# Decoder step: output projection and first eight FFN units run over two token parts

## What was changed

The output projection and the first eight FFN units run twice, once for each half of the tokens (260 columns): all eight units for the first half, then all eight for the second. The split weights of those units stay in free slots of `acts` between the two passes (`held`). ScalarE and VectorE evacuate, square, sum and normalize each half apart; the order in which they take this work and the weight splits is written out by hand. In the first eight FFN units the second norm's factor is applied ahead of the product instead of behind it, and so it is dropped from the loop over the later units as well, whose sigmoid reads PSUM directly. The table for Ln is loaded by a small activation ahead of its use, and the transposes of the new `x` are moved into the second pass of the FFN units. The slots of the hidden activations (`HD`) are swapped to make room. The later parts change only in counts of semaphores. The diff is cut; the loops of ScalarE, VectorE and TensorE over this stage are shown.

```diff
+        with nc.sbuf_tensor("acts_below", [P, 40, T], F32), nc.sbuf_tensor("acts_f32", [P, 24, T], F32) as acts_f32:
+            pass
         acts = sb("acts", [P, 64, T], F32R)
...
-        XN, OA, GB, MG, HN, HD = (0, 8), (16, 24), (32, 40), (48, 56), (0, 8), (16, 16 + FT)
+        XN, OA, GB, MG, HN, HD = (0, 8), (16, 24), (32, 40), (48, 56), (0, 8), (40, 18)
...
+        def span(hf):
+            return slice(hf * TH, (hf + 1) * TH)
+
+        def half(par, hf):
+            return pp[par][:, hf, 0:TH]
...
+        WO_AT = {2: 16, 3: 20, 4: 24, 5: 28, 6: 32, 7: 36}
+        WF_AT = {0: 44, 3: 22, 4: 26, 5: 30, 6: 34, 7: 60}
+
+        def held(slot, low):
+            flat = acts[:, slot:slot + 4].rearrange("p a t -> p (a t)")
+            return flat[:, low * 2 * T:low * 2 * T + D].rearrange("p (k n) -> p k n", n=P)
+
+        def weights_of(table, n):
+            if n not in table:
+                b = n if table is WO_AT else n - 1
+                return wh[:, b], wl[:, b]
+            return held(table[n], 0), held(table[n], 1)
...
+        def scratch(slot, hf):
+            return acts_f32[:, slot - 40, span(hf)]
+
+        SQ_AT, HN_AT, GU_AT, FS_AT, FM_AT, FH_AT = 40, 42, 48, 56, 57, 58
...
+            def prep_held(u, n, table):
+
+                eng.wait_ge(E(f"raw_in{n % 4}"), 16 * (u // 4 + 1))
+                act(weights_of(table, n)[0], raw[:, n % 4], AF.Copy).then_inc(E("hi_ready"), 1)
...
+            def load_log():
+                act(rt[:, 2 * NB - 1:2 * NB], eps[:], AF.Ln)
+
...
-                ch.then_wait(act(halves(X(x)), pr[:, :, 0:TH], AF.Ln, bias=eps[:, 0:1], scale=1.0 / D))
-                act(X(x), X(x), AF.Exp, scale=-0.5).then_inc(E("n_rs"), 1)
+                ch.then_wait(act(X(x)[:, span(hf)], pr[:, hf, 0:TH], AF.Ln, bias=eps[:, 0:1], scale=1.0 / D))
+                act(X(x)[:, span(hf)], X(x)[:, span(hf)], AF.Exp, scale=-0.5).then_inc(E("n_rs"), 1)
 
 
...
+            UO, UF = 4 * G_OUT, 4 * G_FFI
+
+            def out_done(n, hf):
+
+                eng.wait_ge(*((E("unit_done"), UO + n + 1) if hf else (E("out_first"), n + 1)))
+                if KT * hf + n >= 2:
+                    eng.wait_ge(E("d_acc"), KT * hf + n - 1)
+                act(X(n % 2)[:, span(hf)], half(n % 2, hf), AF.Square).then_inc(E("a_osq"), 1)
+                act(U(n)[:, span(hf)], half(n % 2, hf), AF.Copy, scale=PRM(R_MPOST + n))\
+                    .then_inc(posted(n) if hf else E("out_free"), 1)
+
+            def square_of_x1(j, hf):
+                eng.wait_ge(E("d_x1"), KT * hf + j + 1)
+                if KT * hf + j >= 2:
+                    eng.wait_ge(E("d_facc"), KT * hf + j - 1)
+                act(scratch(SQ_AT + j % 2, hf), U(j)[:, span(hf)], AF.Square).then_inc(E("n_sq"), 1)
+
+            def ffn_high(j, hf):
+                eng.wait_ge(E("d_hn"), KT * hf + j + 1)
+                act(hi_of(HN, j)[:, span(hf)], scratch(HN_AT + j % 2, hf), AF.Copy).then_inc(E("a_nhi"), 1)
+
+            def keep_first(n):
+                eng.wait_ge(E("ffn_first"), n + 1)
+                act(scratch(GU_AT + n, 0), half(n % 2, 0), AF.Copy).then_inc(E("ffn_free"), 1)
+
             eng.wait_ge(E("d_mlo"), KT)
-            for i in range(Q_OUT):
-                for s in range(4):
-                    u = i * 4 + 4 * G_OUT + s
-                    eng.wait_ge(E("unit_done"), u + 1)
-                    eng.wait_ge(E("d_acc"), i * 4 + s - 1 if s else i * 4)
-                    act(halves(X(s % 2)), proj(s % 2), AF.Square).then_inc(E("a_osq"), 1)
-                    act(halves(U(4 * i + s)), proj(s % 2), AF.Copy,
-                        scale=PRM(i * 4 + (R_MPOST + s))).then_inc(posted(s), 1)
-                    prep(u + 2, (s + 2) % 4)
-            inverse_rms(0, 0)
+            eng.wait_ge(E("unit_done"), UO - 2)
+            prep_held(UO + 2, 2, WO_AT)
+            prep_held(UO + 3, 3, WO_AT)
+            for n in range(KT):
+                out_done(n, 0)
+                if n < 4:
+                    if n == 1:
+                        eng.wait_ge(E("unit_done"), UO)
+                    prep_held(UO + n + 4, n + 4, WO_AT)
+                if n == 6:
+                    prep_held(UF, 0, WF_AT)
+
+            load_log()
+            inverse_rms(0, 0, 0)
+            out_done(0, 1)
+            for j in range(KT):
+                square_of_x1(j, 0)
+                if j == 1:
+                    out_done(1, 1)
+                if j == 2:
+                    prep_held(UF + 1, 1, WF_AT)
+                if j == 3:
+                    out_done(2, 1)
+                if j == 4:
+                    prep_held(UF + 2, 2, WF_AT)
+                if j == 5:
+                    out_done(3, 1)
+            load_log()
+            out_done(4, 1)
+            inverse_rms(1, 1, 0)
+            prep_held(UF + 3, 3, WF_AT)
+            for j in range(KT):
+                ffn_high(j, 0)
+                if j == 0:
+                    out_done(5, 1)
+                if j == 2:
+                    prep_held(UF + 4, 4, WF_AT)
+                if j == 3:
+                    out_done(6, 1)
+                if j == 5:
+                    prep_held(UF + 5, 5, WF_AT)
+
+            out_done(7, 1)
+            load_log()
+            inverse_rms(2, 0, 1)
+            keep_first(0)
+            prep_held(UF + 6, 6, WF_AT)
+            for j in range(KT):
+                square_of_x1(j, 1)
+                if j == 0:
+                    keep_first(1)
+                if j == 2:
+                    keep_first(2)
+                    prep_held(UF + 7, 7, WF_AT)
+                if j == 5:
+                    keep_first(3)
+            load_log()
+            keep_first(4)
+            inverse_rms(3, 1, 1)
+            for j in range(KT):
+                ffn_high(j, 1)
+                if j in (0, 3):
+                    keep_first(5 + j // 3)
+            keep_first(7)
 
             def turned_x1(j):
                 eng.wait_ge(E("p_x1t"), j + 1)
                 act(U(8 + j, TP), (PO, PM)[j % 2], AF.Copy).then_inc(E("a_x1t"), 1)
 
-            for j in range(KT):
-                eng.wait_ge(E("d_x1"), j + 1)
-                act(hi_of(HN, j), U(j), AF.Copy, scale=PRM(R_FPRE + j)).then_inc(E("a_nhi"), 1)
-                if j:
-                    eng.wait_ge(E("d_facc"), j)
-                act(X(1), U(j), AF.Square).then_inc(E("n_sq"), 1)
-                if j:
-                    turned_x1(j - 1)
-            prep(4 * G_FFI + 2, 2)
-            inverse_rms(1, 0)
+            for p in range(KT // 2):
+                eng.wait_ge(E("ffn_free"), 2 * p + 1)
+                if p:
+                    turned_x1(2 * p - 1)
+                    eng.wait_ge(posted(0), 2 * G_FFI + p)
+                act(scratch(FS_AT, 0), scratch(GU_AT + 2 * p, 0), AF.Sigmoid)
+                eng.wait_ge(E("unit_done"), UF + 2 * p + 1)
+                act(scratch(FS_AT, 1), half(0, 1), AF.Sigmoid).then_inc(E("a_sgate"), 1)
+                turned_x1(2 * p)
+                if p in (1, 2):
+                    u = UF + KT + p - 1
+                    eng.wait_ge(E(f"raw_in{u % 4}"), 16 * (u // 4 + 1))
+                    eng.wait_ge(E("unit_done"), UF + p + 1)
+                    act(wh[:, p - 1], raw[:, p - 1], AF.Copy).then_inc(E("hi_ready"), 1)
+                eng.wait_ge(posted(1), 2 * G_FFI + p + 1)
+                act(hi_of(HD, p), acts_f32[:, FH_AT - 40], AF.Copy).then_inc(E("a_hhi"), 1)
             turned_x1(KT - 1)
...
+            with eng.Fori(2, Q_FFI) as i:
                 u0 = i * 4 + 4 * G_FFI
...
                     prep(u0 + 2 * jj + 2, (2 * jj + 2) % 4)
-                    eng.wait_ge(E("d_slr"), j)
-                    eng.wait_ge(posted(0), j + 2 * G_FFI + 1)
-                    act(U(1), U(0), AF.Sigmoid).then_inc(E("a_sgate"), 1)
+                    eng.wait_ge(E("unit_done"), u0 + 2 * jj + 1)
+                    eng.wait_ge(posted(0), j + 2 * G_FFI)
+                    act(halves(U(1)), proj(0), AF.Sigmoid).then_inc(E("a_sgate"), 1)
                     prep(u0 + 2 * jj + 3, (2 * jj + 3) % 4)
                     eng.wait_ge(posted(1), j + 2 * G_FFI + 1)
                     act(hi_of(HD, j), U(3), AF.Copy).then_inc(E("a_hhi"), 1)
...
-            for i in range(Q_OUT):
-                for s in range(4):
-                    add_square(4 * i + s, s % 2, 2, 4 * i + s)
-                    prep(i * 4 + 4 * G_OUT + s + 2, (s + 2) % 4)
+            UO, UF = 4 * G_OUT, 4 * G_FFI
+
+            def prep_held(u, n, table):
+
+                hi, lo = weights_of(table, n)
+                eng.wait_ge(E("hi_ready"), u + 1)
+                tt(lo, raw[:, n % 4], hi.bitcast(F32), SUB).then_inc(E("lo_ready"), 1)
+
+            def sum_squares(n, hf):
+
+                eng.wait_ge(E("a_osq"), KT * hf + n + 1)
+                acc, x = X(2)[:, span(hf)], X(n % 2)[:, span(hf)]
+                if n == 0:
+                    cp(acc, x).then_inc(E("d_acc"), 1)
+                else:
```

(243 more changed lines are left out.)

## The computation

```python
def _rmsnorm(x, g):
    xf = x.astype(jnp.float32)
    y = xf * lax.rsqrt(jnp.mean(xf * xf, axis=-1, keepdims=True) + EPS) * g.astype(jnp.float32)
    return y.astype(x.dtype)
...
    merged = jax.nn.sigmoid(ga) * out_a + jax.nn.sigmoid(gb) * out_b
    x = x + _rmsnorm(merged @ w_o, n_mix_post)

    hn = _rmsnorm(x, n_ffn_pre)
    gate, up = jnp.split(hn @ w_fi, 2, axis=-1)
    x = x + _rmsnorm((jax.nn.silu(gate) * up) @ w_fo, n_ffn_post)
```

## The kernel as it stood

| what | value |
|---|---|
| time, median of 3 runs | 1094.26 us (1091.63 to 1094.43) |
| profiled execution, own time | 1095.17 us |
| profiled execution, span | 1093.4 us |
| TensorE matmul busy | 1050.9 us, 96% |
| VectorE busy | 574.3 us, 53% |
| ScalarE busy | 434.6 us, 40% |
| DMA, mean over the span | 92 GB/s |
| granted TensorE clock, mean | 0.99 |

### Its profile

The page is one execution under the profiler, slowest core; times in us unless marked ns, Lnnn a source line. Parts: engine busy times, 40 slices in busy tenths (PEclk is TensorE's granted clock), DMA queues, the critical chain, the costliest instruction groups (busy, mean ns, idle before and its releaser), DMA issues.

```text
span 1093.4 us, 21673 instructions
## 1 busy us (share of the span) xinstructions
PE 1050.9 (96%) x8542; PEld 1034.9 (95%) x8542; DVE 574.3 (53%) x1031; ACT 434.6 (40%) x588; POOL 2.9 (0%) x9
## 2 busy tenths in 40 slices
PE   4899999999999999999999999699999999999997
PEld 3899999999998899999999998699999999999997
DVE  2666657656665888833333233764545454522223
ACT  5434424443542888722222234643232323222222
POOL 0000000000000000000000000000000000000000
PEclk9999999999998999999999999899999999999999
DMA  5533322322332233233323343033323332233322
GB/s 156 163 90 99 98 69 87 98 79 77 98 108 61 69 86 86 78 96 96 96 79 94 96 155 104 20 97 96 96 81 92 96 95 80 65 93 94 94 77 78
DMA packets 182881, 100.36 MB, mean 92 GB/s; under 512 B 3709, under 2 KB 181378, under 8 KB 182594
## 3 DMA queue, kind: packets, MB, share of 16 engines
q1 hardware_dynamic: 164898, 90.87, 27.9%
q10 hardware_dynamic: 17792, 8.91, 2.7%
q0 software_dynamic: 160, 0.15, 0.0%
HBM read 90.79 MB, written 9.13 MB: 91 GB/s over the span
## 4 chain that ended last, share of the span: by engine, by line
PE 91%; DVE 3%; ACT 2%; issue 1%; DMA 1%; SPq 1%; DVEq 0%; ACTq 0%
PE proj L1201 79%; PE pr L1300 5%; PE pi L1349 1%; DMA raw<-in_w_in 1%; PE pr L1354 1%; PE pr L1323 1%; PE pi L1331 1%; PE pi L1392 1%; PE pr L1392 1%; PE pi L1337 0%; ACT wh L333 0%; SPq L241 0%; DVE tmp L1100 0%; DVE acts L1088 0%; DVE raw L1180 0%
## 5 line engine op out<-in xcount | busy, mean ns | idle before, releaser
L1201 PE MATMUL proj<-acts,wh 128*128 128x260 f32 x4928 | 809.2, 286 | 15.8 <-DVE acts L1088 9.2
L1201 PEld LDWEIGHTS proj<-acts,wh 128*128 128x128 f32 x4928 | 681.7, 190 | 20.9 <-DVE acts L1088 10.8
L1201 PE MATMUL proj<-acts,wl 128*128 128x260 f32 x2464 | 498.2, 284 | 0.0
L1201 PEld LDWEIGHTS proj<-acts,wl 128*128 128x128 f32 x2464 | 381.7, 189 | 0.0
L695 DVE TENSOR_TENSOR wl<-raw,wh 128x1024 fp32r<-128x1024 f32 (+2 forms) x164 | 190.9, 1164 | 277.1 <-ACT wh L333 277.0
L333 ACT ACTIVATE wh<-raw 128x1024 fp32r<-128x1024 f32 (+2 forms) x164 | 165.9, 1012 | 359.1 <-PE proj L1201 350.2
L1300 PE MATMUL pr<-tmp 128*128 128x64 f32 (+1 forms) x512 | 65.8, 271 | 2.1 <-DVE tmp L925 2.1
L1300 PEld LDWEIGHTS pr<-tmp 128*128 128x128 f32 x512 | 62.4, 191 | 2.9 <-DVE tmp L925 2.3
L783 DVE TENSOR_TENSOR tmp<-tmp 128x256 f32<-128x256 f32 x56 | 23.7, 423 | 24.5 <-PE pr L1300 24.4
L651 ACT ACTIVATE acts<-tmp 128x520 f32 (+1 forms) x21 | 13.4, 640 | 42.4 <-DVE tmp L1148 42.4
L648 ACT ACTIVATE tmp<-tmp 128x520 f32<-128x520 f32 x21 | 13.5, 642 | 40.0 <-DVE tmp L1139 40.0
(11 more groups left out here) (240 smaller groups left out, 712.1 us busy)
## 6 DMA issues: line engine op xcount, KB each, us to landing
raw<-in_w_in SPq DMA_DIRECT2D x64, 512.0 KB, 4.0
raw<-in_w_ffn_in SPq DMA_DIRECT2D x44, 512.0 KB, 3.7
raw<-in_w_ffn_out SPq DMA_DIRECT2D x16, 384.0 KB, 3.0
raw<-in_w_ffn_out SPq DMA_DIRECT2D x16, 320.0 KB, 2.8
tmp<-in_state_hgrn ACTq DMA_DIRECT2D x8, 512.0 KB, 4.1
out<-tmp ACTq DMA_DIRECT2D x8, 512.0 KB, 3.2
raw<-in_w_branch_a SPq DMA_DIRECT2D x8, 512.0 KB, 3.5
raw<-in_w_branch_b SPq DMA_DIRECT2D x8, 512.0 KB, 3.5
```

Source lines behind the costliest of these rows:

```text
L1201: o = mm(pp[par][:, hf, 0:TH], w, x[:, hf * TH:(hf + 1) * TH], start=start and n == 0, stop=stop and n == 2)
```

## Timing with the edit

The edit saved 1.2% of the run time.

The changed kernel took 1081.60 us (median of 4 runs, 1080.43 to 1083.95) beside 1094.35 us for the kernel before (4 runs, 1091.63 to 1098.58): 12.75 us less, ratio 0.9884 with a 95% interval of 0.9861 to 0.9908. The profiled execution has a span of 1078.7 us (own time 1080.43 us), TensorE busy 1043.1 us or 97%.

What follows compares the result with a forecast made beforehand. TensorE was taken to set the time except at the joint between output projection and FFN. Taking off 15 us of waiting and adding 6 that remain gave 1094.3 - 15 + 6 = 1085.3, say 1085 us, between 1080.5 and 1091.5.

Steps and rivals of the forecast that it cites:

- about 15 us of waiting: Between output projection and FFN: of 31.97 us, about 15 us in which TensorE waits for first norm and new x.
- 23.6 us of cover: Projection's second pass: eight half units of about 2.95 us each keep TensorE busy, with no matmul or weight load added.
- a chain of about 21 us: One half's Ln and Exp, new x, second factor, two weight splits and first normalized block, to run behind the cover.
- 6 were expected to remain as waits: Waits left after the change: about 1.5 us at projection start, 3 in first FFN half unit, 1.5 over later joints.
- The 1.5 us at the start of the projection: Expected remaining wait at the projection's start, about 1.5 us, where the third split waits for the last merged block.
- The 3 us expected in the first FFN half unit: Expected remaining wait, about 3 us, where the second half's sum waits behind ScalarE's eight rounding copies.
- Ln and Exp: 4 us predicted: First part of a half's chain: Ln and Exp, about 4 us with a 1.28 us table load.
- 10 us predicted: Part of a half's chain: eight blocks of new x at three VectorE operations of 0.42 us, 10 us.
- The 1.5 us for later joints: Expected remaining waits of 1.5 us in all, spread over the joints after the first FFN half unit.
- The strongest way to the other side: ScalarE, stuck behind a late weight or x block, holds back evacuations, 3 us at each of six joints: 1095 to 1098 us.

## Looking back

### Why the prediction was right

**The cause.** Before the change TensorE had nothing to do between output projection and FFN while ScalarE and VectorE formed a norm and the new x, and then went through the first two FFN units at VectorE's pace. The change made the kernel 12.75 us faster (1094.35 to 1081.60 us) because this work of one token half now runs while TensorE multiplies the other half. Two runs show it, each with the same work in another order: with the first half's norm and new x held back until the projection had ended the kernel took 1103.69 us, and with the second half's held back until the first FFN pass had ended 1103.66 us. Each was 22 us above the changed kernel and each slower than the kernel before.

**What was taken away.** The prediction counted the stretch from the last projection unit to the first unhindered FFN unit, 32 us, took the work off it and found about 15 us of waiting. The waits that the trace names there add to 11.8 us (7.1 us for the first block, 2.1 for the following ones, 1.4 for the sum, 1.2 for a PSUM tile). Another 1.3 us is the lower clock: the first 12 FFN matmuls took from 689.39 to 692.15 us, 2.76 us, where 12 take 1.44 us later on. How much of that reached the end is to be seen in the timelines of TensorE and VectorE in the kernel before:

```profile
692.15 0.82 PE L1441 MATMUL pi<-ident,tmp 128*128 128x128 f32 x4
...
694.24 0.60 PE L1441 MATMUL pi<-ident,tmp 128*128 128x128 f32 x4
695.07 0.76 PE L1201 MATMUL proj<-acts,wh 128*128 128x260 f32 x4 [0.23 <-DVE acts L1088]
```

```profile
694.26 0.76 DVE L1088 SCALAR_TENSOR_TENSOR acts<-tmp,prm,acts 128x520 fp32r<-128x520 f32 x1 [0.61 <-ACT acts L624]
```

The late transposes held back ScalarE and through it VectorE by 0.61 us, once; from then on TensorE waited for VectorE, block by block. So at most some 0.6 us of the gain is the clock's, and the rest is the dependence itself. The step holds. About 2 us of the 15 are in neither figure, and TensorE's timeline shows where most of them lie: a set of transposes holds up the matmuls behind it by 0.36 us (707.12 to 707.48), but lasts 0.60 us where nothing follows (694.24 to 694.84), and a wait is counted only from that end. Six sets with a wait behind them and the first sum (1.15 us beside 0.88) make 1.7 us by these rows.

**The cover.** The prediction set 23.6 us of cover (eight half units of the projection's second pass) against a chain of about 21 us (norm, new x, second norm and first normalized block of one half). In the trace of the changed kernel the projection's first pass ends at 656.75 us and the first normalized block is ready at 676.92, a chain of 20.2 us, and TensorE comes to that block only near 680.4 us (six k-tiles of 0.36 us before it stops for the sum at 682.6). At the second joint, between the two FFN passes, the last normalized block was ready at 707.50 us and wanted near 708.3 (two k-tiles behind the transposes at 707.54). The Trainium skill, "TensorE: Matmul & The Clock Gate", section "What's actually happening", says that the array gets 1.2 GHz when it has been idle and 2.4 GHz when busy. The trace agrees: 0.50 was granted behind the 19.5 us in which TensorE did one sum, in the run with the first half's work held back, where matmuls then started every 0.22 us, and 1.00 in every window of the changed kernel's stage.

**What was left.** This is the term that was mis-sized: of the 15 us, 6 were expected to remain as waits, and 2.1 us remained. The 1.5 us at the start of the projection came as 1.30 us, for the reason given: ScalarE prepares two splits behind the last merged block before it frees the first PSUM tile.

```profile
639.25 0.39 PE L1395 MATMUL proj<-acts 128*128 128x260 f32 x1 [1.30 <-ACT tmp L648]
...
683.52 0.71 PE L1405 MATMUL pr<-extra,ones 128*128 128x260 f32 x2 [0.80 <-DVE extra L1202]
```

(TensorE's timeline of the changed kernel.) The 3 us expected in the first FFN half unit, for the second half's sum of squares, came as 0.80 us. The mechanism was right: ScalarE squares the last projection block right behind its eighth rounding copy. But it turned from the copies to that square at 682.64 us, 25.9 us behind the first pass, and a wait of 3 us would have needed that turn about 2.2 us later. The two large terms of that chain were sized well (Ln and Exp: 4 us predicted, 657.55 to 661.15 us measured, with two table loads in it; new x with its squares and three sums of the second half: 10 us predicted, 661.18 to 671.39 us measured); the 3 us was a round figure beside them and not their difference from the cover. The wait is the difference of two spans of some 26 us, so an error of 8% in one is 2.1 us of wait. The 1.5 us for later joints was 0. So a gain of 9 us was expected and 12.75 measured; the 1081.60 us lie inside the stated range of 1080.5 to 1091.5, but only 1.1 us above its lower end. The sum closes: 13.3 us gained in the traces and 2.1 us left make 15.4, beside the 15 counted.

**The strongest way to the other side** was ScalarE stuck behind a late weight block. It did wait once for one, and nothing followed (ScalarE's timeline of the changed kernel):

```profile
644.31 1.06 ACT L367 ACTIVATE acts<-raw 128x1024 fp32r<-128x1024 f32 x1 [1.11 <-DMA raw<-in_w_out]
```

**What carried little or none of the gain.** Loading the Ln table early in the kernel before took 0.9 us off it, counted in one execution of each from the small transposes ahead of the output projection to the end (ratio 0.9992, 0.9977 to 1.0007, so unclear in the runs). Its removal from the changed kernel added 0.6 us on the same count (1083.05 us). The later FFN loop became shorter on VectorE and gained nothing. These rows of TensorE's timelines are the first matmuls of the ninth FFN unit, before and after:

```profile
746.50 0.64 PE L1201 MATMUL proj<-acts,wh 128*128 128x260 f32 x4
```

```profile
731.87 0.64 PE L1366 MATMUL proj<-acts,wh 128*128 128x260 f32 x4
```

From there to the end it is 1093.4 - 746.50 = 346.9 us before and 1078.7 - 731.87 = 346.8 us after, so practically all of the 13.3 us lie in the output projection and the first eight FFN units. What the second norm's factor, moved ahead of the product, is worth inside that stretch was not tried alone; both kernels with one half's work held back have it too, and both are slower than the kernel before.

### What to carry to other kernels

Where a norm over all output blocks stands between two matmul stages, run both stages over two halves of the tokens and let the norm of one half run under the matmuls of the other: on TensorE the halves are free if each product was already issued for both of them. Write down for each half how long its chain on the other engines is and how long the cover is; here it was 20.2 us under about 23.6 at the first joint, and losing either cover made the kernel slower than it was without the split, because the bare chain of a half (21 to 22 us with its slow start) is longer than the 15 us of waiting that it replaced. When engines take a hand-written order, look for the short job that a matmul waits for (a square, a sum) behind a long run of other work, and ask what slack that run has. Here the 0.80 us of waiting had such a cause, but to take the square ahead of the last rounding copy was not tried, and it could have gained little: the eighth block was ready at 683.80 us, and without the wait TensorE would have wanted it at about 683.6 (684.43 less 0.80).

### What the runs showed of the hardware

The table load that is placed automatically in front of an activation did not wait for that activation's input: without the loads by hand it started 0.02 us behind the previous ScalarE instruction, at 661.26 us, and the sum that the Ln reads began on TensorE only at 661.72. So an early load by hand gained only what of the automatic load ran on behind the input's arrival, and only where it came earlier than the automatic one. In the kernel before, put into an idle stretch ahead of other work, it gained 0.84 of 1.28 us: the automatic load ran from 681.91 to 683.19 us, and the sum was back at about 682.3. At the first Ln of the changed kernel it stood where the automatic one stands and gained nothing. The Trainium skill, "ScalarE: Activation LUTs", section "What ACT_TABLE_LOAD costs", gives 1283 ns for the load and a drain of about 1380 ns with it. The load agrees (1.28 us); the drain does not show here: in the kernel before the Ln ended at 683.90 us, the load began at 683.92 and the Exp at 685.21.

```profile
681.91 1.28 ACT L341 ACT_TABLE_LOAD   x1
683.21 0.69 ACT L341 ACTIVATE extra<-pr,eps 128x520 f32<-128x520 f32 x1
683.92 1.28 ACT L342 ACT_TABLE_LOAD   x1
685.21 0.64 ACT L342 ACTIVATE extra<-extra 128x520 f32<-128x520 f32 x1
```

The measurement decides: a switch cost 1.3 us here, and Ln followed by Exp took a load for each.
